# A wait for the output stores at the end of GpSimd's program

## The diff under test

GpSimd's program gets one more instruction at its end, outside the loop over the layers: a wait until `s_out` has reached 80, which is what ScalarE's program also ends with. Nothing else differs.

```diff
@@ -638,6 +638,7 @@
                 for p in range(1, NBUF):
                     pool.wait_ge(s_y[p], scattered_all(l, p))
                 G.memset(gcur[:, 0:1], 0).then_inc(results_in, 1)
+            pool.wait_ge(s_out, 80)
 
         @block.scalar
         def _(act):
```

## The computation

```python
def hierarchical_moe(h, w_group, w_expert, w_gate, w_up, w_down):
    ...
    a = jnp.einsum('td,edf->tef', x, w_gate)
    b = jnp.einsum('td,edf->tef', x, w_up)
    hid = jax.nn.silu(a) * b * combine[:, :, None].astype(x.dtype)
    y = jnp.einsum('tef,efd->td', hid, w_down)
...
        x = x + g2 * hierarchical_moe(h, ...)     # last step of a layer
    y_prompt = x                                  # (1, 128, 1024)
...
    y_sample = x                                  # (1, 256, 1024)
    return (y_prompt, y_sample, new_k, new_v)
```

## Baseline

| | |
|---|---|
| median of three runs | 807.68 us |
| the profiled execution's own time | 807.68 us |
| its span in the profile | 805.9 us |
| TensorE busy | 636.3 us (79%) |
| VectorE busy | 299.6 us (37%) |
| ScalarE busy | 136.3 us (17%) |
| GpSimd busy | 131.9 us (16%), 207 instructions |
| DMA queue of the output stores (q10) | 2,672 packets, 8.21 MB |

### One profiled run, no edit

The page is one execution under the profiler, slowest core; times in us unless marked ns, Lnnn a source line. Parts: engine busy times, 40 slices in busy tenths (PEclk is TensorE's granted clock), DMA queues, the critical chain, the costliest instruction groups (busy, mean ns, idle before and its releaser), DMA issues.

```text
span 805.9 us, 12492 instructions
## 1 busy us (share of the span) xinstructions
PE 636.3 (79%) x4569; PEld 347.5 (43%) x4569; DVE 299.6 (37%) x714; ACT 136.3 (17%) x325; POOL 131.9 (16%) x207
## 2 busy tenths in 40 slices
PE   3899998999988899996446564987999994664580
PEld 3443343447857655553223231747555542322230
DVE  2304527664246344443111214556344442112124
ACT  3111144552145100000000002545000000000000
POOL 1000130000000234432111101002133432111001
PEclk9899999999998999999667878899999998677686
DMA  9999759960483899999999997996999999999976
GB/s 335 429 426 432 278 119 400 365 255 38 176 355 122 350 421 413 424 420 420 423 426 420 423 424 295 422 429 268 406 423 417 421 419 421 426 425 422 427 317 240
DMA packets 39272, 291.52 MB, mean 362 GB/s; under 512 B 7716, under 2 KB 9180, under 8 KB 20144
## 3 DMA queue, kind: packets, MB, share of 16 engines
q1 hardware_dynamic: 28384, 269.31, 80.7%
q0 software_dynamic: 8160, 13.24, 5.2%
q10 hardware_dynamic: 2672, 8.21, 2.6%
HBM read 285.73 MB, written 17.56 MB: 376 GB/s over the span
## 4 chain that ended last, share of the span: by engine, by line
PE 58%; DMA 30%; DVE 6%; issue 2%; SPq 2%; ACT 2%; POOL 0%; POOLq 0%; DVEq 0%
DMA ring<-in_moe_w_in 23%; PE bank L1679 18%; PE bank L1395 8%; PE bank L1710 7%; PE bank L1320 4%; PE bank L1495 3%; DMA ring<-in_ada_w 3%; PE bank L1641 2%; PE bank L1503 2%; PE bank L1546 2%; PE bank L1455 2%; PE bank L1433 1%; PE bank L1466 1%; PE bank L1804 1%; DMA rows<-qkv 1%
## 5 line engine op out<-in xcount | busy, mean ns | idle before, releaser
L1679 PE MATMUL bank<-ring,qkv 128*32 128x256 f32 (+1 forms) x1472 | 146.5, 450 | 65.2 <-DMA ring<-in_moe_w_in 64.4
L1679 PEld LDWEIGHTS bank<-ring,qkv 128*32 128x32 f32 (+1 forms) x1472 | 84.9, 141 | 115.6 <-issue 85.5
L1165 DVE COPY qkv<-bank 128x512 f32<-128x512 f32 x48 | 33.2, 692 | 237.9 <-PE bank L1641 237.9
L589 POOL DMA_INDIRECT results<-adaw,scur x48 | 49.4, 1029 | 311.5 <-DVE adaw L1188 271.4
L846 ACT ACTIVATE qkv<-bank 128x128 f32<-128x128 f32 x48 | 13.3, 277 | 426.5 <-PE bank L1679 426.5
L1679 PE MATMUL bank<-adaw,qkv 128*32 128x256 f32 (+1 forms) x320 | 48.2, 467 | 38.3 <-DMA adas<-in_moe_w_in 38.3
L1395 PE MATMUL bank<-ring,hT 128*128 128x512 f32 x144 | 66.6, 618 | 1.3 <-DVE hT L929 1.3
L1710 PE MATMUL bank<-ring,qkv 128*32 128x512 f32 (+1 forms) x368 | 65.7, 601 | 0.8 <-DVE qkv L1177 0.8
L1679 PEld LDWEIGHTS bank<-adaw,qkv 128*32 128x32 f32 (+1 forms) x320 | 26.5, 144 | 56.2 <-issue 49.3
L579 POOL DMA_INDIRECT adaw<-rows,gcur x40 | 41.3, 1031 | 31.1 <-POOL gcur L576 31.1
L1395 PEld LDWEIGHTS bank<-ring,hT 128*128 128x128 f32 x144 | 27.8, 198 | 38.0 <-issue 36.5
(11 more groups left out here) (244 smaller groups left out, 791.1 us busy)
## 6 DMA issues: line engine op xcount, KB each, us to landing
ring<-in_moe_w_in SPq DMA_DIRECT2D x41, 2048.0 KB, 21.2
ring<-in_moe_w_out SPq DMA_DIRECT2D x44, 1024.0 KB, 24.1
adaw<-in_ada_w SPq DMA_DIRECT2D x13, 2048.0 KB, 12.1
ring<-in_ada_w SPq DMA_DIRECT2D x11, 2048.0 KB, 16.2
adaw<-in_moe_w_in SPq DMA_DIRECT2D x10, 2048.0 KB, 26.1
xT<-in_moe_w_in SPq DMA_DIRECT2D x10, 1536.0 KB, 23.0
hT<-in_moe_w_out SPq DMA_DIRECT2D x10, 1024.0 KB, 27.5
ring<-in_attn_w_qkv SPq DMA_DIRECT2D x3, 2048.0 KB, 35.7
```

The costliest lines, as they stand in the source:

```text
L589: pool.indirect_dma_start(res, bass.IndirectOffsetOnAxis(ap=scur[:, p, :], axis=0), yout[:, p], None, bounds_check=res_limit, oob_is_err=F ...
L1165: V.tensor_copy(xgT[:, p], bank[2][:, :]).then_inc(xgT_ready, 1)
L1679: last = T.matmul(bank[p][64 * a + m * h:64 * a + m * (h + 1), 0:2 * P], xk[:, k % 4, k // 4, m * h:m * (h + 1)], gate_up_of(b, k)[:, :, a ...
```

## Forecast, written ahead of the run

The read back (4.50 us), six VectorE additions and the third output store, landing at 805.7 us, were taken to bound the end; the wait adds 0 to 0.1 us, so no change: 807.8 us, range 806.6 to 809.8.

## On the chip

New time over old: 1.0094, so slower.

The kernel with the wait takes 816.40 us, the median of 7 runs (812.07 to 817.82 us), against 807.55 us for 7 runs of the kernel before (806.53 to 809.40 us). The ratio is 1.0094 with a 95% interval of 1.0070 to 1.0117: slower by 0.9%, which is small and clear of the noise. The forecast was no change, 807.8 us, in a range that ended at 809.8 us.

A forecast was written before the change was run, and what follows sets the result against it.

The forecast's parts named there:

- GpSimd has nothing left to do between its last memset and the end of the span: GpSimd's program end: after its 0.10 us memset at 790.52 us, nothing of its own until the span ends at 805.9 us.
- the wait is released with ScalarE's and adds 0 to 0.1 us to the path: End of GpSimd's program: same semaphore and value, 80, as ScalarE's wait; a few 0.02 us hand-ons, 0 to 0.1 us.
- The way to the other side: GpSimd's closing work, after the change starting with the last landing, is long enough to show: about 811 us; slower 13%.
- three steps of 1.0 to 1.3 us: GpSimd's closing work, priced from indirect-transfer dispatches (0.98 to 0.99 us) and 1.28 us idling behind a scatter: about 811 us.
- no transfer, addition or matmul moves: Whole kernel: the change removes nothing and only adds one semaphore wait in an idle engine; no change, 83%.
- the third store was said to land at 802.8 + 0.34 + 2.6 = 805.7 us: Kernel's end: store start, issue time and median issue-to-landing added up, within 0.2 us of the end of the span.

## Review

### Why the prediction was wrong

**The main cause.** When the program closes, each engine runs a drain, an instruction of its sequencer that does not count as busy. GpSimd's takes 8 us. In the kernel before it started as soon as the last scatter had landed, at 790.5 us, and was over at 798.6 us, 7 us before the last output store landed at 805.5 us. The new wait stands ahead of this drain, so the drain starts when the stores have landed, at 806.7 us, and ends 7.91 us later. Behind the last landing the kernel before needed 0.4 us to its end and the kernel after 8.3 us: 7.9 us of the 9.0 us by which the profiled spans differ. With the wait kept and a drain put ahead of it, where GpSimd idles, the closing drain shrank to 47 ns and the time was 808.17 us, against 810.17 us of the kernel before timed beside it (ratio 0.9984, 0.9963 to 1.0006). With the wait kept and the closing drain left out it was 808.52 us (0.9986, 0.9969 to 1.0003).

**The step that failed: that GpSimd has nothing left to do between its last memset and the end of the span.** It was read from a timeline of GpSimd, which leaves out what does not count as busy. The drain was in the trace of before, 8,045 ns from 790.5 us on, among the instructions of L155, the line `with ExitStack() as ctx:` that opens the kernel's context, and the chain of work showed 0.12 us of it at 790.50 us. An engine that shows as idle near its program's end may be in its drain.

**That the wait is released with ScalarE's and adds 0 to 0.1 us to the path: the release was right, the sum was not.** Both engines passed the wait at 806.6 us in the trace of after. The same wait at the end of SyncE's program, whose drain behind it took 7 ns, left the time at 808.34 us against 810.17 us of the kernel before beside it. What was missing from the sum is the term behind the wait, 7.9 us.

**The way to the other side was named and mis-sized.** The prediction said that GpSimd's closing work might have been covered by the 15 us under the read back and would start with the last landing after the change; that is what happened. It priced this work at three steps of 1.0 to 1.3 us, taken from the dispatch of a scatter and from GpSimd's idling behind one, and came to 811 us, with a chance of 13% for slower. The term measured 7.91 us, more than twice the 3.2 us by which 811 us lies above the forecast. Neither number it was scaled from has to do with a drain.

**That no transfer, addition or matmul moves: right.** From the memset to the third store both kernels need 12.3 us, a store lands in 2.6 us in both, and TensorE is busy for 636.3 and 635.8 us. One reading in it was off, without effect on the forecast: the third store was said to land at 802.8 + 0.34 + 2.6 = 805.7 us, but the 2.6 us from issue to landing hold the 0.34 us already, and ScalarE's wait was over at 805.5 us.

**The 1.1 us that remain** were there at the memset already, in code that the change doesn't touch. TensorE's mean granted clock was 0.893 of full in the profile of before and 0.885 in that of after. The seven runs of after fall into two groups beside the same figure: two at 0.890 and 0.893 took 812.33 and 812.07 us, five at 0.885 to 0.887 took 816.34 to 817.82 us. So the body of one kernel varies by more than 1.1 us. Seven runs of the kernel before spread over 2.9 us too, and 31 on another occasion over 7 us, so nothing is read into it. Of the 0.94% in the ratio the 7.9 us make 0.98%, and its interval (0.70 to 1.17%) holds them.

**Moving the start of the drain moves the end.** With GpSimd waiting for VectorE's last addition, so that the drain began 2.5 us ahead of the last landing, it stuck out by 5.4 us instead of 8.1 us, and the kernel took 813.12 us, ratio 1.0045 (1.0020 to 1.0070) to before.

The Trainium skill, page "Perfetto Trace Analysis", section "Sequencer-only Instruction (DRAIN, etc)", says that the profiler counts such an instruction only from the moment at which its semaphores are satisfied until it has executed. The trace agrees: GpSimd's drain is recorded as 7,910 ns from 806.7 us, behind the wait, and none of the 15 us of waiting is in it. So the 8 us are no wait for a semaphore.

The Trainium skill, page "VectorE: DVE Perf Modes", section "The DRAIN you can't avoid", puts the drains that every program has at its start and end at about 12 ns, on all five engines. ScalarE's 8 ns agree with that. GpSimd's 8,045 ns and VectorE's 1,266 ns, which covers its last addition of 1.23 us, do not; there the measurement decides.

### What to carry to other kernels

Ahead of a change at the end of an engine's program, list what that engine runs behind it, the sequencer's instructions included: the closing drain is in the trace, at the line that opens the kernel's context, though the busy time leaves it out and the chain of work showed 0.12 us of its 8.05 us. If GpSimd has issued transfers of its own, let it come to its last drain early, or drain once where it idles (8.05 us hidden at 791 us, 47 ns left for the end). Let an engine with a short closing drain wait for the last stores: 7 to 8 ns behind the wait for SyncE and ScalarE here, against 7.9 us for GpSimd.

### What the runs showed of the hardware

- A drain of GpSimd took 0.18 us at the start of the program (0.05 us when nothing was issued since the one before), 1.21 us behind 14 transfers that GpSimd had issued, 4.12 us behind 48 and 8.05 us behind 110. All of these had landed. The lengths go by the count for 14 and 48 (86 ns each), but not for 110 (73 ns each). That the last had landed 0.1 us or 15 us before made little difference: 8,045 ns against 7,910 ns, and the longer record covers the memset of 0.10 us beside it.
- The time is spent once. A second drain of GpSimd, 15 us behind the start of the first, took 47 ns.
- One more engine waiting for the same semaphore was released within the same 0.1 us as the first, and cost nothing that could be measured.
